# Depthwise convolution by shared taps: two transfer accumulators per chunk, four product buffers and new engine orders

### What does this kernel compute?

```python
def conformer_conv(u, conv_w, ln_g, ln_b):
    a, gate = jnp.split(u, 2, axis=-1)
    c = a * jax.nn.sigmoid(gate)
    c = lax.conv_general_dilated(            # causal, depthwise, width 31, 768 channels
        c, conv_w.astype(c.dtype)[:, None, :], window_strides=(1,),
        padding=[(CONV_WIDTH - 1, 0)], dimension_numbers=("NWC", "WIO", "NWC"),
        feature_group_count=CONV_CH)
    c = layer_norm(c, ln_g, ln_b)
    return jax.nn.silu(c)

# layer 0:
h = rms_norm(x, mix_norm_g[0])
u = h @ w_in_a[0]                            # 1024 tokens, 1024 -> 2*768 (GLU) + 256 (memory queries)
mixed = conformer_conv(u[..., :2 * CONV_CH], conv_w[0], conv_ln_g[0], conv_ln_b[0])
mem_out = memory_attention(u[..., 2 * CONV_CH:], mk, mv, mem_q_norm_g[0])
x = x + jnp.concatenate([mixed, mem_out], axis=-1) @ w_out_a[0]
```

### Which lines change?

Taps move: `PE_TAPS` sum to 12 (16 before), `ADD_TAPS` to 60 (47 before), so VectorE keeps 114 of 186 (123 before). Chunks 0 to 3 have two accumulators each (`CHAINS`), which makes 50 additions, each one transfer of 512 KB moved (41 additions in two halves each before), and VectorE adds one more whole accumulator in four chunks. Chunks 0 to 3 turn over four product buffers, chunks 4 and 5 over two. ScalarE's list changes: `heads_out` comes after `gate(11)`, and the last taps are put inside `memory_attention(0)`. VectorE's duties move between its taps; TensorE has no base for chunk 3 and makes `gated(5, 0)` before the base of chunk 4.

```diff
-PE_TAPS = [0, 0, 0, 4, 4, 8]
-ADD_TAPS = [8, 10, 10, 9, 7, 3]
+PE_TAPS = [0, 0, 0, 0, 4, 8]
+ADD_TAPS = [10, 13, 11, 12, 8, 6]
+CHAINS = [2, 2, 2, 2, 1, 1]
...
+PRODUCTS = {key: n + 1 for n, key in enumerate((c, k) for c in range(len(ADD_TAPS)) for k in range(ADD_TAPS[c]))}
+BUFFER, TURN, _turns = {}, {}, [0] * 4
+for _c, _k in PRODUCTS:
+    if _k >= CHAINS[_c]:
+        _b = sum(_turns) % (4 if CHAINS[_c] == 2 else 2)
+        _turns[_b] += 1
+        BUFFER[_c, _k], TURN[_c, _k] = _b, _turns[_b]
...
-        def added(c):
+        def chain(c, q):
+            if q:
+                return E["cv"][:, c + 3, :] if c % 2 == 0 else C["qmT0"][:, 1, :]
             return E["cv"][:, c + 1, :] if c + 1 < CT else C["sg"][:].rearrange("p a n -> p (a n)")
...
+        def product(c, k):
+            b = BUFFER[c, k]
+            return hb[:, b * T:(b + 1) * T] if b < 2 else C["pb0"][:, b - 2, :]
...
             for c in range(CT):
-                for k in range(ADD_TAPS[c] - 1):
-                    i = ADD_BEFORE[c] + k
-                    pool.wait_ge(sem("tap_ready"), PROD_BEFORE[c] + k + 2)
-                    for h in range(2):
-                        q = slice(h * 512, (h + 1) * 512)
-                        if k >= 1:
-                            wait_added(pool, i, (h,))
-                        pool.dma_start(added(c)[:, q], product(i)[:, q], accum_op=ALU.add).then_inc(sem(f"tap_added{i % 2}{h}"), 16)
+                for k in range(CHAINS[c], ADD_TAPS[c]):
+                    pool.wait_ge(sem("tap_ready"), PRODUCTS[c, k])
+                    landed(pool, c, k - CHAINS[c])
+                    pool.dma_start(chain(c, k % CHAINS[c]), product(c, k), accum_op=ALU.add
+                                   ).then_inc(sem(f"tap_added{BUFFER[c, k]}"), 16)
...
             diagonal(4)
+            taps(3, 7, 10)
+            gate(10)
+            taps(3, 10, CW)
+            taps(4, 0, 2)
+            gate(11)
+            act.wait_ge(sem("conv_ready"), 4)
+            diagonal(5)
             heads_out("hm0", 0, lambda pr, h: C["qmT0"][:, pr, h * 512:(h + 1) * 512])
-            taps(3, 5, CW)
-            gate(10)
-            taps(4, 0, 3)
-            gate(11)
-            diagonal(5)
-            taps(4, 3, CW)
-            taps(5, 0, CW)
-            memory_attention(0)
+            taps(4, 2, 6)
+            memory_attention(0, lambda t: taps(4, 6 + t, 7 + t) if t < 2 else taps(5, 2 * t - 4, 2 * t - 2))
...
-                wait_added(dve, ADD_BEFORE[c] + ADD_TAPS[c] - 1)
-                dve.tensor_tensor(cv[:, c, :], cv[:, c, :], added(c), ALU.add).then_inc(sem("conv_ready"), 1)
+                for q in range(CHAINS[c]):
+                    landed(dve, c, chain_end(c, q))
+                    ins = dve.tensor_tensor(cv[:, c, :], cv[:, c, :], chain(c, q), ALU.add)
...
-            conv_base(3)
...
+            gated(5, 0)
             conv_base(4)
+            gated(5, 1)
             head_jobs("hm0")
-            gated(5, 0)
-            gated(5, 1)
```

More of the change, by code:

```diff
@@ L37 @@
 CW = 31
-PE_TAPS = [0, 0, 0, 4, 4, 8]
-ADD_TAPS = [8, 10, 10, 9, 7, 3]
+PE_TAPS = [0, 0, 0, 0, 4, 8]
+ADD_TAPS = [10, 13, 11, 12, 8, 6]
+CHAINS = [2, 2, 2, 2, 1, 1]
 BASES = [sum(n > 0 for n in PE_TAPS[:c + 1]) for c in range(len(PE_TAPS))]
-ADD_BEFORE = [sum(n - 1 for n in ADD_TAPS[:c]) for c in range(len(ADD_TAPS))]
-PROD_BEFORE = [sum(ADD_TAPS[:c]) for c in range(len(ADD_TAPS))]
+PRODUCTS = {key: n + 1 for n, key in enumerate((c, k) for c in range(len(ADD_TAPS)) for k in range(ADD_TAPS[c]))}
[5 more added lines that the diff above has]
+        BUFFER[_c, _k], TURN[_c, _k] = _b, _turns[_b]
 V_TAPS = [list(range(p + n, CW)) for p, n in zip(PE_TAPS, ADD_TAPS)]
@@ L348, in diagonals @@
         def diagonals(c):
-            return C["pb0"][:, c % 2, 0:PE_TAPS[c] * P].rearrange("p (j n) -> p j n", j=PE_TAPS[c])
+            v = C["mkraw"][:, 0].rearrange("p t n -> p (t n)") if c == 4 else C["pb0"][:, 1, :]
+            return v[:, 0:PE_TAPS[c] * P].rearrange("p (j n) -> p j n", j=PE_TAPS[c])
         def swish(n):
@@ L378, in raw_heads, with landed, chain_end @@
             return C["hb2"][:] if name == "hq0" else hb[:]
-        def added(c):
+        def chain(c, q):
+            if q:
+                return E["cv"][:, c + 3, :] if c % 2 == 0 else C["qmT0"][:, 1, :]
             return E["cv"][:, c + 1, :] if c + 1 < CT else C["sg"][:].rearrange("p a n -> p (a n)")
[L383 to L390, removed]
+        def product(c, k):
+            b = BUFFER[c, k]
+            return hb[:, b * T:(b + 1) * T] if b < 2 else C["pb0"][:, b - 2, :]
+        def landed(eng, c, k):
+            if k >= CHAINS[c]:
+                eng.wait_ge(sem(f"tap_added{BUFFER[c, k]}"), 16 * TURN[c, k])
+        def chain_end(c, q):
+            return max(k for k in range(ADD_TAPS[c]) if k % CHAINS[c] == q)
         def chunk_done(eng, n):
@@ L719, in values_across, with memory_attention @@
                 out_hi(key, [(dst, v)])
-            def memory_attention(l):
+            def memory_attention(l, beside):
                 for t in range(TT + 1):
@@ L725, in memory_attention @@
                         weights_across(l, t)
+                        beside(t)
                     if t >= 1:
@@ L823, in diagonal @@
             def diagonal(c):
-                if BASES[c] >= 3:
-                    act.wait_ge(sem("base_ready"), BASES[c] - 2)
                 for j in range(PE_TAPS[c]):
@@ L832, in taps @@
                     j = PE_TAPS[c] + k
-                    i = ADD_BEFORE[c] + k - 1
                     if k == 0:
                         act.wait_ge(sem("cin_ready"), 2 * c + 2)
-                        to = added(c)
-                    else:
-                        wait_added(act, i - 1)
-                        to = product(i)
+                    if k < CHAINS[c]:
+                        to = chain(c, k)
+                    else:
+                        if TURN[c, k] > 1:
+                            act.wait_ge(sem(f"tap_added{BUFFER[c, k]}"), 16 * (TURN[c, k] - 1))
+                        to = product(c, k)
                     act.activation(to, E["cin"][:, c % 2, j:j + T], ACT.Copy, scale=cw[:, c, j:j + 1]).then_inc(sem("tap_ready"), 1)
@@ L868, in _ @@
             advance(1)
-            taps(0, 0, 3)
+            taps(0, 0, 5)
             gate(2)
-            taps(0, 3, 5)
+            taps(0, 5, 8)
             gate(3)
@@ L874, in _ @@
             memory_copies(0, 0)
+            taps(0, 8, 9)
             advance(3)
             memory_copies(0, 1)
+            taps(0, 9, CW)
             advance(4)
-            taps(0, 5, CW)
+            taps(1, 0, 3)
             gate(4)
-            taps(1, 0, 5)
+            taps(1, 3, 7)
             gate(5)
@@ L883, in _ @@
             advance(5)
-            taps(1, 5, 6)
+            taps(1, 7, 8)
             memory_copies(1, 0)
             advance(6)
+            taps(1, 8, 9)
             memory_copies(1, 1)
             advance(7)
-            taps(1, 6, CW)
+            taps(1, 9, CW)
             gate(6)
@@ L894, in _ @@
             advance(8)
-            diagonal(3)
             load_router(0)
@@ L900, in _ @@
             advance(9)
-            taps(3, 0, 3)
+            taps(2, TT + 2, CW)
+            taps(3, 0, 4)
             gate(8)
-            taps(3, 3, 5)
+            taps(3, 4, 7)
             gate(9)
@@ L1476, in beside @@
                         advance(1)
-                    if k == 7:
+                    if k == 5:
                         glu(1, 0)
@@ L1484, in beside @@
                         advance(3)
-                    if k == 20:
+                    if k == 19:
                         advance(4)
                 if c == 1:
-                    if k == 2:
+                    if k == 1:
                         glu(2, 0)
-                    if k == 4:
+                    if k == 3:
                         key_norm(0)
-                    if k == 8:
+                    if k == 7:
                         glu(2, 1)
@@ L1495, in beside @@
                         advance(5)
-                    if k == 13:
+                    if k == 12:
                         advance(6)
+                    if k == 14:
+                        key_norm(1)
                     if k == 16:
-                        key_norm(1)
-                    if k == 18:
                         advance(7)
@@ L1504, in beside @@
                         glu(3, 0)
-                    if k == 4:
[L1506 to L1514, removed]
+                    if k == 5:
+                        glu(3, 1)
+                    if k == 7:
+                        advance(8)
+                if c == 3:
+                    if k == 1:
+                        head_norm("hm0")
+                    if k == 2:
+                        advance(9)
+                    if k == 4:
                         glu(4, 0)
-                    if k == 4:
+                    if k == 8:
```

(14 more changed lines are left out.)

### What did one profiled run look like?

How to read it: one execution, slowest core, us unless ns; L and a number is a source line. 1 busy time by engine, 2 the same in 40 slices (tenths; PEclk the granted TensorE clock), 3 DMA queues, 4 the chain that set the end, 5 groups by cost and what they waited for, 6 DMA issues and landing times.

```text
span 1431.6 us, 20866 instructions
## 1 busy us (share of the span) xinstructions
PE 1207.5 (84%) x7849; PEld 1023.3 (71%) x7849; DVE 888.4 (62%) x1680; ACT 635.9 (44%) x1115; POOL 271.6 (19%) x227
## 2 busy tenths in 40 slices
PE   3897798888599947999938999998999993999990
PEld 2786676645299946888818999786878982887870
DVE  4686767569542465777758434544784446677765
ACT  5434423444531233666636323436662132666750
POOL 1023223320000004666500000000000001463330
PEclk9998998989799977999968999999999995999995
DMA  5368757540060136999957110000005132899958
GB/s 194 104 154 150 154 104 133 96 80 1 15 235 1 75 106 250 391 377 373 333 201 265 37 54 23 23 1 16 1 1 192 45 147 95 295 383 364 374 223 352
DMA packets 102425, 229.73 MB, mean 160 GB/s; under 512 B 26005, under 2 KB 57751, under 8 KB 92344
## 3 DMA queue, kind: packets, MB, share of 16 engines
q1 hardware_dynamic: 57656, 158.46, 30.5%
q0 software_dynamic: 29664, 55.09, 15.2%
q10 hardware_dynamic: 15008, 14.87, 3.0%
HBM read 189.04 MB, written 49.28 MB: 166 GB/s over the span
## 4 chain that ended last, share of the span: by engine, by line
PE 57%; DMA 14%; issue 12%; DVE 11%; ACT 5%; SPq 0%; POOL 0%; DVEq 0%; POOLq 0%; ACTq 0%
DMA cv<-hb 9%; PE PS L1706 7%; PE PS L1708 7%; PE PS L1707 7%; PE PS L1877 6%; PE PS L1865 4%; PE PS L1866 4%; PE PS L1867 4%; PE PS L1846 3%; DMA wraw<-in_moe_w_in 2%; PE PS L2088 2%; PE PS L1683 2%; DMA yg<-ybuf 1%; PE PS L1741 1%; PE PS L1799 1%
## 5 line engine op out<-in xcount | busy, mean ns | idle before, releaser
L1706 PE MATMUL PS<-whi,hth_a 128*128 128x256 f32 x768 | 225.4, 294 | 15.9 <-DVE htl_a L1578 12.6
L583 POOL DMA_INDIRECT xg<-hn,idx x62 | 64.6, 1042 | 830.5 <-DVE idx L1298 707.1
L1708 PE MATMUL PS<-whi,htl_a 128*128 128x256 f32 x768 | 219.1, 285 | 0.0
L1707 PE MATMUL PS<-wlo,hth_a 128*128 128x256 f32 x768 | 218.6, 285 | 0.0
L634 ACT ACTIVATE whi<-wraw 128x2048 fp32r<-128x2048 f32 (+1 forms) x81 | 152.4, 1884 | 86.6 <-PE PS L1708 57.2
L1092 DVE TENSOR_TENSOR wlo<-wraw,whi 128x2048 fp32r<-128x2048 f32 (+1 forms) x81 | 182.7, 2256 | 7.8 <-ACT whi L634 7.8
L1706 PEld LDWEIGHTS PS<-whi,hth_a 128*128 128x128 f32 x768 | 147.3, 192 | 19.3 <-DVE htl_a L1578 13.5
L1865 PE MATMUL PS<-whi,xth 128*128 128x256 f32 x496 | 147.2, 297 | 2.9 <-ACT xth L669 2.9
L1707 PEld LDWEIGHTS PS<-wlo,hth_a 128*128 128x128 f32 x768 | 147.8, 192 | 2.4 <-issue 2.4
L1708 PEld LDWEIGHTS PS<-whi,htl_a 128*128 128x128 f32 x768 | 146.8, 191 | 0.0
L590 POOL DMA_INDIRECT ybuf<-ysb,idx x62 | 130.1, 2099 | 67.6 <-DVE ysb L1325 27.4
(11 more groups left out here) (275 smaller groups left out, 2670.2 us busy)
## 6 DMA issues: line engine op xcount, KB each, us to landing
wraw<-in_moe_w_in SPq DMA_DIRECT2D x62, 1024.0 KB, 9.0
cv<-hb POOLq DMA_DIRECT2D x78, 256.0 KB, 3.6
dn<-in_moe_w_down SPq DMA_DIRECT2D x32, 512.0 KB, 10.1
hb<-in_moe_w_down SPq DMA_DIRECT2D x30, 512.0 KB, 10.1
X<-in_x SPq DMA_DIRECT2D x16, 512.0 KB, 7.0
hn<-hb ACTq DMA_DIRECT2D x16, 512.0 KB, 2.7
yg<-ybuf SPq DMA_DIRECT2D x8, 1024.0 KB, 11.8
wraw<-in_w_in_a SPq DMA_DIRECT2D x12, 512.0 KB, 6.9
```

The lines of the kernel that those rows point to most:

```text
L1706: pe.matmul(o, hi(k)[:, tok], whi(n)[:, ws], start=k == 0, stop=False)
L1707: pe.matmul(o, hi(k)[:, tok], wlo(n)[:, ws], start=False, stop=False)
L1708: ins = pe.matmul(o, lo(k)[:, tok], whi(n)[:, ws], start=False, stop=k == nk - 1)
```

### How fast was the old version?

| What | Value |
|---|---|
| Median of 3 runs | 1437.27 us (1432.67 to 1438.99) |
| Profiled execution, its own time | 1433.63 us |
| Its span | 1431.6 us |
| PE, DVE, ACT, POOL busy | 1207.5, 888.4, 635.9, 271.6 us |
| Chain that ended last, 0 to 420 us: additions by transfer (`DMA cv<-hb`) | 30.0% of it |

### What happened to the run time?

New time over old: 0.9907, so faster.

The changed kernel takes 1418.47 us (median of 4 runs, 1417.68 to 1421.33) against 1435.19 us for the kernel before: a ratio of 0.9907, 95% interval 0.9888 to 0.9926. In a second set of runs, beside experiments, it was 1417.57 against 1435.70 us, 0.9864 (0.9841 to 0.9887). The medians differ by 17 and by 18 us; by the two ratios the kernel is faster by 13 and by 20 us, where 31 us were predicted. The time lies inside the predicted range; the gain is about half of the forecast.

What follows compares the result with a forecast made beforehand. VectorE's program, and upstream each chunk's one addition chain, were taken to bound the convolution's end. Gains of 14.61, 13.52 and 6.6 us, at most 34.7, less about 4, saved about 31: 1406 us, range 1386 to 1427 (8 in 10).

Steps and rivals of the forecast that it cites:

- the gain from the wait for scores: Early in memory attention: VectorE's wait for scores, put down to ScalarE's late products; most of 13.52 us would go.
- the price of the products inside the attention: ScalarE's products standing inside memory attention, together with a rest of the waits: about 4 us set against the gain.
- The prediction's way to end on the other side: Additions still last in every chunk, eight attention tiles each 2 to 3 us later: some 1450 us; slower had chance 0.06.
- The two accumulators: Convolution chunks: two parallel addition chains with four buffers let ScalarE and transfers run ahead; most of 14.61 us goes.
- the wait at the end of chunk 3: VectorE standing for the last addition by transfer after its own taps of chunk 3: most of 14.61 us would go.
- VectorE's own work: VectorE in the convolution: nine taps leave (11.5 us), four accumulator sums come (4.9 us), a net gain of 6.6 us.
- What the prediction left unchanged: Everything after the LayerNorm's first step at 370.43 us: taken as unchanged, only moving earlier.

### Why was the prediction right in direction and missed the size?

**The main cause.** The kernel got 17 us faster (1435.2 to 1418.5 us) because memory attention, the loop over eight token tiles beside the end of the convolution, begins 28 us earlier (ScalarE starts on its exponentials at 273.4 instead of 301.1 us), and about 12 of these 28 us were given back inside the attention, which now holds eight of ScalarE's tap products. Two runs frame it. With all products made ahead of the attention again, and all else as changed, the exponentials began at 306.3 us and the kernel took 1436.2 us against 1431.2, slower than before by 0.33%. With six of the eight products inside the attention left out of the work, it took 1404.9 us against 1417.6 for the changed kernel, and the stretch from exponentials to LayerNorm fell from 80.9 to 67.2 us.

Two steps of the prediction failed: the gain from the wait for scores, and the price of the products inside the attention. A gain that the prediction hadn't counted hid a part of it.

**The price of products inside the attention** (set at 4 us, together with what remains of waits) is the first failed step, by its size. The attention grew from 69.3 to 80.9 us, 11.6 us. Of the gaps between one tile's maximum and the next, two are 15 us long and four others 6 to 9 us. In both long ones VectorE stands at the end of a chunk for the last addition (3.45 and 4.12 us), and what comes behind in its list is late for the others: the next maximum, and a split for which TensorE waits 4.03 us. ScalarE makes products between a tile's weights and the next exponentials and waited 2.06 us for a buffer. No one wait holds it all. With additions in halves the last wait fell to 1.75 us and the attention to 77.7 us, with no gain in the whole time that can be told from the spread. With the last wait moved behind the attention the LayerNorm began no earlier (354.6 against 354.2 us), as the last sum then came at the very end. TensorE's clock explains little: its mean granted clock over this stretch, as a share of full speed, was 0.90 before and 0.89 after. The prediction's way to end on the other side had this mechanism, with 2 to 3 us for each of the eight tiles; 11.6 us are 1.4 us for each. (By its own terms that way gives 1453 to 1461 us, and not 1450.)

**The 13.5 us for the second tile's scores** (the prediction calls them the first scores of the attention, puts the wait down to ScalarE, late by its products, and expects most of it to go) is the second. It stayed, 13.39 us. It lies between the first and the second tile's maximum, and in both kernels TensorE's list makes the base of chunk 5 there: 13.9 us before, 14.5 us after (264.90 to 279.44). ScalarE's first exponentials ended at about 304 us before and 276.6 after, within 4 us of that base's end: two things ended nearly together, and the prediction named one. A run separates them: in the kernel before with only the last five products moved into the attention, the exponentials began 16.4 us earlier, and still 8.38 of the 13.52 us stayed, up to the end of TensorE's base. The Trainium skill, page "PSUM — Partial Sum Buffer", section "Engine vs sequencer instructions", says that TensorE's matrix products start and complete in program order; the trace agrees, the second scores start at 279.28 us as the last products of the base run out.

**What the prediction left out.** VectorE began chunk 5 29.1 us earlier, close to the forecast of 31 us, but by luck and not by its sum. By VectorE's busy time and waits up to there, the 29.1 us are 15.9 us of waiting for ScalarE's copies of the memory queries, 5.9 us less waiting for additions, 5.2 us less for the gates (28.5 against 34.4 us, and 9.1 against 14.3 us), 4.7 us less work, and 2.6 us of new waits against it; the wait for the second scores gave 0.1 us. The prediction had nothing for the first and largest of these: it named no lead before chunk 3, and 23.3 us were there when chunk 3 began. In chunk 2 VectorE had stood 15.9 us for the copies, the last of which came at 215.8 us; after the change it came at 192.3 us, and VectorE's work on them stood in chunk 3, with no wait. The order of TensorE's list has a part in it: the base of chunk 3, which is gone, stood ahead of these queries, from 179.3 to 188.9 us. This is read from the traces of the two kernels; no run puts this piece back alone.

**The two accumulators** (the largest single term of the prediction, since they take VectorE's wait for additions away). Together with the nine taps that they carry they are worth nothing measurable here. With one accumulator per chunk, additions in halves and nine taps given back to VectorE, the kernel took 0.9879 of the time before; the changed kernel took 0.9907 and 0.9864 in two sets of runs. Whether the accumulators alone gain what the nine taps cost isn't shown. VectorE's waits for additions fell only from 34.4 to 32.6 us in sum: they left chunk 0 and nearly left chunk 3, and stand in chunks 1, 2, 4 and 5. That the wait at the end of chunk 3 (14.61 us) would go was right (1.35 us), but with one accumulator it went as well. What cleared it is in the rest of the change: the order of ScalarE's and VectorE's lists, four product buffers, no TensorE base for chunk 3. These weren't tried apart.

**VectorE's own work** (nine taps off, four sums on, 6.6 us): 4.9 us less in the whole execution. Small, and right in kind.

**What the prediction left unchanged** (everything behind the LayerNorm's first step) was so: 1061.2 us before, 1061.7 after.

Both are needed, VectorE's lead and the place of the late products inside the attention. Moving the late products into the attention in the kernel before, without the rest, brought 0.47% (0.29 to 0.65%); the lead from the rest, with all products ahead of the attention, brought less than nothing.

### What carries over to other kernels?

When work is moved from in front of a latency-bound loop into it, price it per round of the loop and by the waits that it brings into every engine's list, not by the free share of the engine; here six products of 1 us and their additions cost 13 us. Before a wait is counted as gain, ask what else ends within a few us of its releaser: here a TensorE block stood in the same gap and kept all of it. List every wait of the engine that you count on, and not only those that the change was made for: here the largest that went, 15.9 us, was for another engine's copies. And a resource that shows long waits (one accumulator) need not be what sets them: undo it before you credit it.

### What did the runs show of the hardware?

An addition by transfer in a series, in the last two chunks, where little else moved, takes 5.05 us from issue to issue for 512 KB, and 4.0 us when issued as two transfers of 256 KB in two parallel series. It landed 4.5 us after issue for 512 KB and 3.5 to 3.6 us for 256 KB. From 60 to 250 us, with additions to two accumulators in flight and loads beside them, the 512 KB additions had medians of 5.4 to 6.7 us by buffer; in the kernel with one accumulator and halves, those of 256 KB had 3.6 and 4.0 us there. So in the last two chunks doubling the size of one such transfer costs about 1 us on 3.5, and a series of whole transfers is slower by a quarter than two series of halves.

The Trainium skill, page "DMA: Bandwidth & Descriptors", section "Anatomy of one DMA — SWDGE (gpsimd) path", gives 2.0 us plus size over 436 GB/s; an estimate by it is 3.2 us for 512 KB and 2.6 us for 256 KB, and the adding transfers measured here are 0.9 to 1.3 us above it; the measured times are what counts for this kernel.
